# Three of eight weight panels of the second input projection computed as products of rounded parts

**Profile.** One profiled execution on the slowest core, in us unless ns is written; L12 is line 12 of the kernel. 1 busy time (PEld: TensorE's weight loads), 2 busy tenths in 40 slices (PEclk: granted clock), 3 DMA queues, 4 the chain that ended last, 5 costly groups with the idle time before them and its releaser, 6 DMA issues. The chain is left out here.

```text
span 2403.3 us, 36868 instructions
## 1 busy us (share of the span) xinstructions
PE 2332.0 (97%) x11673; PEld 1907.2 (79%) x11673; DVE 1856.4 (77%) x4221; ACT 1147.0 (48%) x1992; POOL 177.7 (7%) x204
## 2 busy tenths in 40 slices
PE   7989999999999999999999999999999999999997
PEld 5766467868887888888888867788788888888886
DVE  5677776778997788888888855699877777777776
ACT  5674247332485544444444436317744444444443
POOL 1000000001470000000000000026400000000000
PEclk9999999999999999999999999999999999999999
DMA  6534641572214666776676641411255555555553
GB/s 250 195 113 148 239 165 36 194 270 80 91 42 165 246 254 247 258 257 249 251 258 251 253 172 71 149 52 55 90 193 190 192 192 192 192 191 187 190 189 134
DMA packets 144610, 429.28 MB, mean 179 GB/s; under 512 B 15230, under 2 KB 21374, under 8 KB 144510
## 3 DMA queue, kind: packets, MB, share of 16 engines
q1 hardware_dynamic: 144510, 428.08, 49.7%
HBM read 426.99 MB, written 1.05 MB: 178 GB/s over the span
## 5 line engine op out<-in xcount | busy, mean ns | idle before, releaser
L3500 PE MATMUL bank<-v_parts,weighted_high 128*128 128x512 f32 x1936 | 524.3, 392 | 0.5 <-DVE weighted_low L3646 0.5
L3486 PE MATMUL bank<-h_t_parts,u_t_high 128*128 128x512 f32 x1792 | 442.7, 389 | 0.4 <-DVE u_t_low L3621 0.4
L3500 PEld LDWEIGHTS bank<-v_parts,weighted_high 128*128 128x128 f32 x1936 | 348.1, 189 | 65.6 <-issue 2.6
L3486 PEld LDWEIGHTS bank<-h_t_parts,u_t_high 128*128 128x128 f32 x1792 | 336.3, 188 | 70.7 <-DVE u_t_low L3621 0.9
L3568 ACT ACTIVATE u_t_high<-u_ring 128x1024 fp32r<-128x1024 f32 x224 | 237.2, 1059 | 171.7 <-DMA u_ring<-in_peer_u 167.8
L3587 ACT ACTIVATE activated<-activated 128x256 f32<-128x256 f32 x224 | 93.7, 418 | 466.0 <-DVE activated L3634 466.0
L3621 DVE TENSOR_TENSOR u_t_low<-u_ring,u_t_high 128x1024 fp32r<-128x1024 f32 x224 | 273.8, 1222 | 41.2 <-ACT u_t_high L3568 33.9
L3500 PE MATMUL bank<-v_parts,weighted_low 128*128 128x512 f32 x968 | 299.0, 390 | 0.0
L3628 DVE TENSOR_TENSOR v_parts<-v_ring,v_parts 128x1024 fp32r<-128x1024 f32 x240 | 291.9, 1216 | 4.0 <-ACT v_parts L3575 4.0
L3575 ACT ACTIVATE v_parts<-v_ring 128x1024 fp32r<-128x1024 f32 x240 | 253.1, 1054 | 63.5 <-PE bank L3500 62.6
L3489 PEld LDWEIGHTS bank<-h_t_parts,u_t_low 128*128 128x128 f32 x1792 | 244.5, 190 | 17.5
(11 more groups left out here) (601 smaller groups left out, 3476.5 us busy)
## 6 DMA issues: line engine op xcount, KB each, us to landing
v_ring<-in_peer_v SPq DMA_DIRECT2D x242, 512.0 KB, 3.2
u_ring<-in_peer_u SPq DMA_DIRECT2D x224, 512.0 KB, 4.5
panel<-in_l_w_in SPq DMA_DIRECT2D x15, 2048.0 KB, 8.1
late_tiles<-in_ada_w SPq DMA_DIRECT2D x54, 512.0 KB, 4.2
mod_ring<-in_ada_w SPq DMA_DIRECT2D x42, 512.0 KB, 4.6
panel<-in_peer_w_q SPq DMA_DIRECT2D x8, 2048.0 KB, 7.8
early_u<-in_peer_u SPq DMA_DIRECT2D x22, 512.0 KB, 3.3
panel<-in_l_w_out SPq DMA_DIRECT2D x4, 2560.0 KB, 8.8
```

The source lines that it names most:

```text
L3486: nc.tensor.matmul(banks[2 + k][:, :], UTH[:, k, j, :], H2[:, j, :, :].rearrange("p a s -> p (a s)"), start=(j == 0), stop=False, skip_gro ...
L3500: last = nc.tensor.matmul(banks[4 + 2 * t + half][:, :], w[:, t * P:(t + 1) * P], v[k][:, half * 512:(half + 1) * 512], start=opens and n ...
```

**Old kernel.**

| what | value |
|---|---|
| time, median of 3 runs | 2406.74 us (2406.36 to 2407.39) |
| profiled execution: own time; its span | 2404.57 us; 2403.3 us |
| TensorE busy, VectorE busy, ScalarE busy | 2332.0, 1856.4, 1147.0 us |
| granted TensorE clock, mean over the span | 0.995 |
| plain float32 group of eight slices: from one evacuation's start to the next (240.25 to 247.12 us) | 6.87 us |
| one modulation tile on VectorE (L358): product, read of the sum | 1.22 + 0.08 us |
| `src_low` of a slice on VectorE in the stage before (L674) | 0.42 us |
| issue to landing: modulation tile (512 KB); panel (2048 KB) | 4.6 us; 8.1 us |

**Reference program.**

```python
def odd_layer(x, ...):                        # x: 256 x 1024, float32
    h = rms_norm(x, norm_g)
    c_a, c_b, c_g, d_q, d_kv, d_bg, d_g, m_q, m_g = split_cols(h @ w_in, ODD_SPLITS)
    y_c = conformer_conv(c_a, c_b, ...) * silu(c_g)   # a * sigmoid(b), 31 taps, norm, silu
    ...
    mod = silu(c) @ ada_w[l] + ada_b[l]               # second block
```

**Patch.** The first three panels are computed as three products of rounded parts (high x high, high x low, low x high) in the type `F32R`. ScalarE rounds each slice of the weights (`high`, a ring of four) and of the turned rows; VectorE makes the rests (`low`) by subtraction. The two groups of a panel run side by side, slice by slice. The modulation tiles stand between the slices and between pieces of the convolution, and their transfers are issued panel by panel. The gate's turns stand inside the third panel. GpSimd clears `DQT` after the three panels, since the parts lie in its place.

```diff
             def _(sp):
                 issue_early(sp)
-                modulation.load(sp, 28)
+                tiles_ahead = {ps[0]: 6, ps[1]: 8, ps[3]: 4, ps[4]: 10}
                 for p in range(ps[0], ps[-1] + 1):
+                    modulation.load(sp, tiles_ahead.get(p, 0))
                     load_panels(sp, p + 3)
...
+                for i in range(SPLIT):                       # TensorE, SPLIT = 3
+                    wait_acc_free(pe, group(2 * i))
+                    wait_acc_free(pe, group(2 * i + 1))
+                    for k in range(KD):
+                        if i == 0:
+                            pe.wait_ge(src_low, k + 1)
+                        pe.wait_ge(w_low, i * KD + k + 1)
+                        high, low = high_of(i, k), slice_in(LOW_SLOTS, i, k)
+                        for t in range(NT):
+                            for x, (lhs, w) in enumerate(((SRC_HIGH, high), (SRC_HIGH, low), (SRC_LOW, high))):
+                                last = nc.tensor.matmul(acc_bank(group(2 * i + t))[:, :], lhs[:, k, t * P:(t + 1) * P], w,
+                                                        start=(k == 0 and x == 0), stop=(k == KD - 1 and x == 2))
...
+                        if i == 0 and k + 3 < KD:
+                            turn(k + 3)
+                        if i == 2 and k == 2:
+                            beside(4)
-                for i, p in enumerate(ps):
+                for i in range(SPLIT, len(ps)):
...
-                turned_act(act)                              # ScalarE
-                evac(0, 1, 2, 3, 4)
+                for k in range(KD):
+                    act.wait_ge(rows_turned, k + 1)
+                    nc.scalar.activation(SRC_HIGH[:, k, :], turned_bank(k), ACT.Copy, scale=norm_gain(k)).then_inc(src_high, 1)
+                    if k % 2:
+                        nc.scalar.activation(HT[:, k, :], turned_bank(k), ACT.Copy, scale=norm_gain(k)).then_inc(plain_act, 1)
+                    round_w(0, k, k + 1)
+                round_w(1, 0, 4)
+                evac(0, 1)
+                round_w(1, 4, KD)
+                round_w(2, 0, 4)
+                evac(2, 3)
+                round_w(2, 4, KD - 1)
                 act.wait_ge(cleared_d, 1)
...
+                round_w(2, KD - 1, KD)
+                evac(4, 5)
...
-                turned_dve(dve)                              # VectorE
-                modulation.add(f, dve, 28)
+                def lower_w(i, k):
+                    if k == 0:
+                        wait_panel(dve, ps[i])
+                    dve.wait_ge(w_high, i * KD + k + 1)
+                    v.tensor_tensor(slice_in(LOW_SLOTS, i, k), slice_in(slots, i, k), high_of(i, k).bitcast(F32), ALU.subtract)\
+                        .then_inc(w_low, 1)
+                for k in range(KD):
+                    dve.wait_ge(src_high, k + 1)
...
+                    lower_w(0, k)
+                    if k in (3, 6):
+                        modulation.add(f, dve, 2)            # two steps are one tile
+                for k in range(KD):
+                    lower_w(1, k)
+                    if k < 5:
+                        modulation.add(f, dve, 2)
+                for k in range(4):
+                    lower_w(2, k)
                 dve.wait_ge(acc_free["a"], evacuated(3))
                 v.tensor_tensor(flat(0, 512), flat(0, 512), flat(512, 512), ALU.mult).then_inc(glu_done, 1)
+                for k in range(4, KD):
+                    lower_w(2, k)
+                    if k == 5:
+                        modulation.add(f, dve, 2)
                 dve.wait_ge(conv_in, NT)
                 conv(0, 14)
+                modulation.add(f, dve, 8)
...
                 conv(14, 17)
+                modulation.add(f, dve, 4)
```

More of the change, by code:

```diff
@@ L2028, in build @@
     load_early.append((cgain[:, :], bcast(I["l1_c_norm"])))
+    SRC_HIGH = nc.alloc_sbuf_tensor_at("odd_src_high", [P, KD, S], F32R, offset=zone.at)
+    SRC_LOW = nc.alloc_sbuf_tensor_at("odd_src_low", [P, KD, S], F32R, offset=odd_mix_end - NT * MIX * 4)
     DQT = zone("d_q_t", [P, D_HEADS, S])
@@ L2041, in build @@
     cmp_mark = zone.at
+    HIGH_RING = [nc.alloc_sbuf_tensor_at(f"odd_w_high{i}", [P, 512], F32R, offset=zone.at + i * 2048) for i in range(2)]
     RT = zone("cmp_raw_t", [P, 2, D_GROUPS, S])
@@ L2045, in build @@
     OP = OPS[:, 0:2 * CMP_K * OPN].rearrange("p (i k g n) -> p i k g n", i=2, k=CMP_K, g=D_GROUPS)
+    HIGH_RING += [nc.alloc_sbuf_tensor_at(f"odd_w_high{i + 2}", [P, 512], F32R, offset=zone.at + i * 2048) for i in range(2)]
     RAW2 = zone("cmp_raw_twice", [P, NT, 2, D_GROUPS, 2, HD])
@@ L2048, in build @@
     K_SLC, K_WIN, M_Q = 2304, 2560, 3352
+    SPLIT = 3
+    LOW_SLOTS = [nc.alloc_sbuf_tensor_at(f"odd_w_low{i}", [P, SLOT // 4], F32R, offset=o)
+                 for i, o in enumerate((PANELS, PANELS + SLOT, WORK_END - SLOT))]
     dq = lambda h: DQT[:, 2 * (h % 4) + h // 4, :]
@@ L2070, in odd_input, with wait_high_used @@
             [sem(f"odd_{x}{b}") for b in range(2)] for x in ("squared", "means", "roots", "normed"))
-        turned_act, turned_dve, _, turn_ahead, turn_behind = turned_rows(odd_rows, [(HT, C("l1_norm", 0, 8), None)])
+        rows_turned, plain_act, plain_dve, src_high, src_low, w_high, w_low, used = (
+            sem(f"odd_{x}") for x in ("rows_turned", "src_plain_act", "src_plain_dve", "src_high", "src_low", "w_high", "w_low",
+                                      "w_used"))
+        norm_gain = lambda k: C("l1_norm", k)
+        turned_bank = lambda k: banks[4 + k % 4][:, 0:S]
+        slice_in = lambda tiles, i, k: tiles[ps[i] % 3][:, k * 512:(k + 1) * 512]
+        high_of = lambda i, k: HIGH_RING[(i * KD + k) % 4][:, :]
+        def wait_high_used(eng, q):
+            i, k = divmod(q, KD)
+            if k == KD - 1:
+                eng.wait_ge(acc_ready, group(2 * i + 1) + 1)
+            else:
+                eng.wait_ge(used, i * (KD - 1) + k + 1)
         flat = lambda a, w: P1[:, :, a:a + w]
@@ L2159, in beside, with turn @@
                             last.then_inc(conv_turned, 1)
-                for i, p in enumerate(ps):
-                    n = ODD_PANELS[i][1]
+                def turn(k):
+                    if k >= 4:
+                        pe.wait_ge(src_low, k - 3)
+                        pe.wait_ge(plain_act if k % 2 else plain_dve, (k - 4) // 2 + 1)
+                    for t in range(NT):
+                        last = nc.tensor.transpose(banks[4 + k % 4][:, t * P:(t + 1) * P], odd_rows[:, t, k * P:(k + 1) * P],
+                                                   ident[:, :])
+                    last.then_inc(rows_turned, 1)
+                for k in range(3):
+                    turn(k)
+                for i in range(SPLIT):
[6 more added lines that the diff above has]
+                        high, low = high_of(i, k), slice_in(LOW_SLOTS, i, k)
+                        for t in range(NT):
+                            for x, (lhs, w) in enumerate(((SRC_HIGH, high), (SRC_HIGH, low), (SRC_LOW, high))):
+                                last = nc.tensor.matmul(acc_bank(group(2 * i + t))[:, :], lhs[:, k, t * P:(t + 1) * P], w,
+                                                        start=(k == 0 and x == 0), stop=(k == KD - 1 and x == 2))
+                            if k == KD - 1:
+                                last.then_inc(acc_ready, 1)
+                        if k < KD - 1:
+                            last.then_inc(used, 1)
+                        if i == 0 and k + 3 < KD:
+                            turn(k + 3)
+                        if i == 2 and k == 2:
+                            beside(4)
+                pe.wait_ge(plain_act, KD // 2)
+                pe.wait_ge(plain_dve, KD // 2)
+                for i in range(SPLIT, len(ps)):
+                    p, n = ps[i], ODD_PANELS[i][1]
                     w = slots[p % 3][:, 0:KD * n].rearrange("p (k n) -> p k n", k=KD)
@@ L2168, in _ @@
                         for k in range(KD):
-                            if j == 0:
-                                turn_ahead(pe, k)
                             last = nc.tensor.matmul(acc_bank(group(j))[:, 0:n], HT[:, k, t * P:(t + 1) * P], w[:, k, :],
                                                     start=(k == 0), stop=(k == KD - 1))
-                            if j == 0:
-                                turn_behind(pe, k)
                         last.then_inc(acc_ready, 1)
@@ L2202, in root, with round_w @@
                     nc.scalar.activation(ss[:, 1, cols], ss[:, 0, cols], ACT.Sqrt).then_inc(root_done[b], 1)
-                turned_act(act)
-                evac(0, 1, 2, 3, 4)
+                def round_w(i, lo, hi):
+                    for k in range(lo, hi):
+                        q = i * KD + k
+                        if k == 0:
+                            wait_panel(act, ps[i])
+                        if q >= 4:
+                            wait_high_used(act, q - 4)
```

(31 more changed lines are left out.)

**Predicted.** TensorE was taken to bound the stage before, VectorE close behind and ending last after the change. New waits of 5 us less about 2 us of slack and overlap gave 3 us slower, 2409.5 us, range 2401.5 to 2414.5.

**After the run.** Run time stayed within half a per cent, up by 0.31%.

| | before | after |
|---|---|---|
| median | 2405.31 us (2404.37 to 2407.39, 9 runs) | 2412.74 us (2411.15 to 2414.28, 9 runs) |
| ratio, 95% interval | | 1.0031 (1.0022 to 1.0039) |
| span of the profiled execution | 2403.3 us | 2412.0 us |
| first turn of the stage (TensorE) | 224.13 us | 223.64 us |
| turns of the convolved blocks | 341.65 us | 348.21 us |

The changed kernel is slower by 7.4 us, 0.31%. The whole difference lies between the first turn of the stage and the first scores of the next one: 123.46 us before, 133.35 us after, 9.9 us more in these two executions; ahead of it the second is 0.5 us early, and behind it nothing more is lost. The profiled execution of the changed kernel took 2414.28 us itself, 1.5 us above the median, and was the longest of the nine.

A forecast was written before the change was run, and what follows sets the result against it.

The forecast's parts named there:

- TensorE gains at best 7 us: In the stage's first three panels, 48 pieces on TensorE save 8.5 us, less about 1.5 us for a later first product.
- VectorE would end the stage last: At the stage's end VectorE, with little more than 2 us to spare before, finishes last, losing most of TensorE's gain.
- 19.9 us of new work: On VectorE in this stage: 24 rests of the weights at 0.69 us and eight of the rows at 0.42 us.
- 19.5 us of waits: VectorE's idle time in the stage that moved modulation tiles can fill: 8.8, 5.8 and 4.9 us.
- the fifth tile would be late: Second panel: the fifth modulation tile, issued behind a 2048 KB panel needing 8.1 us, causes some 3 us of wait.
- four tiles in a row would outrun the ring of three: After the convolution's fourteenth tap, four successive modulation tiles exceed their three buffers, costing about 2 us more wait.
- the sum: For the whole kernel: 5 us of new waits less about 2 us, so 3 us slower, 2409.5 us.
- waits of 5 us: New waits in the stage: some 3 us in the second panel and about 2 us after the fourteenth tap.
- The 2 us that the sum took off for slack and better overlap: In the stage, about 2 us subtracted from the 5 us of new waits, for spare time and better overlap.
- The other side named: Strongest opposing case: tiles land in time, VectorE closes nearly all idle time, about 4 us of gain stays: 2402.5 us.

**Why the kernel became slower, and what the prediction had right and wrong.**

The main cause of the loss is one transfer. In the second panel VectorE works through five modulation tiles, and the fifth (512 KB) was issued 1.7 us behind a weight panel of 2048 KB; it landed 9.8 us after its issue. VectorE wanted it 4.3 us after the issue and waited 5.5 us, and TensorE, which needs VectorE's rest of each weight slice, stood still for 5.8 us and then ran some 1.4 us longer at its lower clock level (seven products 0.43 us apart instead of 0.23 us). With nothing changed but the order, the tile ahead of the panel, it landed after 4.3 us, the wait was gone, and the kernel took 2406.30 us instead of 2412.74 us: 6.4 of the 7.4 us lost (6.0 us when each is set against the kernel before measured beside it).

The second cause is VectorE's end of the stage. TensorE waited 2.4 us for the last tap of the convolution, and after that wait 32 products took 6.65 us instead of 3.81 us, at a granted clock of 0.54. With the six late modulation tiles cut to 32 of 1024 columns the kernel took 2407.61 us, 5.1 us less; with both edits 2400.81 us. These two costs outweigh TensorE's gain, which was 4.1 us against the kernel before once VectorE was relieved and the tile in time.

Point by point:

- That TensorE gains at best 7 us (8.5 us of shorter products less 1.5 us for a later first one) held as a bound: 4.1 us came out with VectorE relieved, and TensorE still waited 1.7 us at the start and 1.4 us for rests of the second panel in that run.
- That VectorE would end the stage last and TensorE's gain be lost was right in its outcome. With the tile moved, VectorE's last tap ended 116.96 us after the stage's first turn (115.17 us before), TensorE waited 3.2 us for it, and the time was that of before within its interval (1.0008, 0.9998 to 1.0018). The working was rougher: 19.9 us of new work was to fill 19.5 us of waits. Between the first turn and the last tap VectorE's busy time rose by 17.8 us (89.7 to 107.4 us), since its records overlap a little, and its idle time fell from 25.5 to 9.5 us, part of which are new waits for ScalarE's rounded parts. So VectorE ended only 1.8 us later because it had more idle time than was counted, less new work, and new waits that nobody counted; that the result agrees is in part luck.
- That the fifth tile would be late because it stands behind a panel was right. Its wait was put at some 3 us, and the changed kernel's trace has 5.5 us on VectorE and 5.8 us on TensorE; there the tile landed after 9.8 us, and not near the panel's usual 8.1 us. In the trace of the kernel with the six late tiles cut, where the tile is issued in the same place, it landed after 8.2 us and VectorE waited 3.8 us. So the size was low by 0.8 us in one trace and by 2.5 us in the other.
- That four tiles in a row would outrun the ring of three was right: 1.3 us, forecast 2 us.
- What the sum lacked is the time behind a wait. It had waits of 5 us and nothing for what follows them. The lower clock behind TensorE's idle stretches cost 1.4 us behind the stall and 2.8 us at the stage's end. So 2409.5 us was forecast, with a chance of 0.52 for a time within 0.2% of before and of 0.33 for a slower one, and 2412.74 us measured, 0.31% slower and inside the range.
- The 2 us that the sum took off for slack and better overlap are shown by no run: TensorE waited for the last tap whether the tile came behind the panel (2.4 us) or ahead of it (3.2 us).
- The other side named (tiles in time, 2402.5 us) was not reached by the tile's move, at 2406.30 us; it came near with the tile moved and the idle stretches filled, 2403.89 us, and was passed only with VectorE relieved of work, 2400.81 us.

That the lower clock is a cost of its own, and not only a sign of waiting, is shown by the run in which VectorE did all its work but TensorE filled its idle stretches with products that nobody reads: from the turns of the convolved blocks to the first scores it took 5.93 us instead of 8.32 us, and the kernel 2403.89 us instead of 2406.30 us. The Trainium skill ("TensorE: Matmul & The Clock Gate", part 1) says that the clock is gated to 1.2 GHz when the array has been idle and that activity releases it. The traces here agree, with granted clocks of 0.50 to 0.56 right behind idle stretches of 3.2 to 5.8 us.

On the late tile, the Trainium skill ("DMA: Bandwidth & Descriptors", queues, rings and completion order) says that each transfer engine takes up the descriptors of a ring in order. The trace agrees as far as it goes: behind the panel the small transfer landed 9.8 and 8.2 us after its issue, and 4.1 to 5.1 us after it in the three runs that issued it ahead of the panel; the median of its size over the changed kernel is 5.4 us. No run shows which engine's ring held it.

**What to carry to other kernels.**

When work is moved from TensorE to an engine that feeds it slice by slice, a wait of that engine can become a wait of TensorE: look at what the feeding engine itself waits for, and order small urgent transfers ahead of large ones that are needed late. Price an idle stretch of TensorE with the slow products that may follow it, not by its length alone; here a few throw-away products in it gave 2.4 us back. And count what the feeding engine already carries up to the end of the stage: VectorE's 17.8 us more made its last tap end 1.8 us later even with the late tile in time, and that was enough to use up TensorE's gain.

**What the runs showed of the hardware.**

The lower clock did not follow every idle stretch of the same length. At the stage's start TensorE idled 1.7 us in the changed kernel and in three of the experiments; in one trace the first slices then ran at a granted clock of 0.66 (products up to 0.43 us apart), in the three others at 1.00. At the stage's end an idle 3.2 us was followed at once by a granted clock of 0.50 (eight turns in 1.97 us instead of 1.09 us); behind an idle 2.4 us the same eight turns still ran at 1.00, and the products 1.2 us after them at 0.54. In the second panel an idle 4.1 us was followed by 0.50 and one of 5.8 us by 0.56. The Trainium skill ("TensorE: Matmul & The Clock Gate", part 1) calls the number of slow products at a kernel's start variable from run to run. These traces show such a difference in the middle of a kernel. So a part of one profile's slow stretch can be chance, and a second trace may tell which.

The order of two transfers issued by SyncE set when the smaller one landed: the same 512 KB, wanted at the same point, landed after 4.1 to 5.1 us ahead of a transfer of 2048 KB and after 8.2 to 9.8 us behind it.
